# V as the stationary operand of the weighted sum, the division moved behind it, and a reordered tail of the attention

## The edit

The weighted sum has V as the stationary operand and the probabilities as the moving one, so that its result comes out with features on the partitions. The division by the softmax denominator then works on that result: GpSimd spreads the reciprocals over 64 columns for each head, TensorE transposes them, ScalarE copies them out of PSUM and VectorE multiplies. The weighted sum, this transpose and the transposes of the probabilities stand in one run on TensorE. The projection of a pair's queries is cut in two halves, one iteration apart. The halo's scores go ahead of the last pair's scores, and half of the first embedding matmuls ahead of both. In the first norm, EPS is added on VectorE instead of GpSimd, the first gate matmuls no longer wait for the low part of their operand, and one copy on ScalarE goes behind the normalisation.

```diff
             def weigh_v(j):
                 pe.wait_ge(v_ok, 1)
-                if j >= 1:
-                    pe.wait_ge(o_ok, j)
+                if j >= 2:
+                    pe.wait_ge(o_lo, j - 1)
...
+                for t, first, end in ((1, 0, TOK), (0, 0, P), (2, P, TOK)):
+                    slots = slice(1, 3) if t == 1 else slice(t * 3 // 2, t * 3 // 2 + 1)
                     for h in range(KV):
-                        for kt in range(2):
-                            last = pe.matmul(bank[B_PV][:, (b * KV + h) * HD:(b * KV + h + 1) * HD],
-                                             probT[:, b, kt, h, :], v[:, b + kt, h * HD:(h + 1) * HD],
-                                             start=kt == 0, stop=kt == 1, skip_group_check=True)
+                        last = pe.matmul(bank[B_PV[j % 2]][h * HD:(h + 1) * HD, first:end], v[:, t, h * HD:(h + 1) * HD],
+                                         probT[:, slots, h, :], start=t == 1, stop=t == 2, skip_group_check=True)
-            def turn_o(j):
...
-                    last = pe.transpose(bank[B_OT][:, b * P:(b + 1) * P], o_tok[:, b, :], ident[:, :])
+            def turn_rden(j):
+                pe.wait_ge(rden_spread, j + 1)
                 for b in range(TB):
+                    last = pe.transpose(bank[B_PV[j % 2]][:, TOK + b * P:TOK + (b + 1) * P],
+                                        rden_b[:, j % 2, b].rearrange("p h d -> p (h d)"), ident[:, :])
+                last.then_inc(rden_turned, 1)
...
+            project_q(1, 0, KT // 2)
             for j in range(PAIRS - 1):
                 scores(j)
                 if j == 0:
                     turn_v()
-                if j >= 2:
-                    turn_o(j - 2)
-                project_q(j + 1)
+                project_q(j + 1, KT // 2, KT)
+                if j + 2 < PAIRS:
+                    project_q(j + 2, 0, KT // 2)
+                else:
+                    for k in range(2):
+                        embed(0, 0, k)
                 if j >= 1:
                     weigh_v(j - 1)
+                    turn_rden(j - 1)
                 turn_prob(j)
+            halo_scores()
             scores(PAIRS - 1)
-            halo_scores()
-            turn_o(PAIRS - 3)
+            embed(0, 1, 0)
             weigh_v(PAIRS - 2)
-            for k in range(2):
-                embed(0, 0, k)
+            turn_rden(PAIRS - 2)
             turn_prob(PAIRS - 1)
             halo_turn_prob()
-            turn_o(PAIRS - 2)
+            embed(0, 1, 1)
             halo_weigh_v()
             weigh_v(PAIRS - 1)
             halo_turn_o()
-            for k in range(2):
-                embed(0, 1, k)
-            turn_o(PAIRS - 1)
+            turn_rden(PAIRS - 1)
...
+            def rden_out(j):          # ScalarE
+                sc.wait_ge(rden_turned, j + 1)
+                copy(rdenT[:, :], bank[B_PV[j % 2]][:, TOK:2 * TOK]).then_inc(rdenT_ok, 1)
+            def divide_o(j):          # VectorE
+                pv = bank[B_PV[j % 2]]
+                ve.wait_ge(rdenT_ok, j + 1)
+                ve.tensor_tensor(pv[:, 0:TOK], pv[:, 0:TOK], rdenT[:, :], ALU.mult).then_inc(o_ok, 1)
+            def spread_rden(j):       # GpSimd
+                gp.wait_ge(rden_ok, j + 1)
+                gp.tensor_copy(rden_b[:, j % 2], rden[:, j % 2].unsqueeze(3).to_broadcast([P, TB, KV, HD])).then_inc(rden_spread, 1)
+            for j in range(PAIRS - 1):
+                spread_rden(j)
+                if j < PAIRS - 2:
+                    lows(UNIT["q", 3] + j, UNIT["q", 4] + j)
...
+                if k == 0:            # gates: the products with the high part first
+                    pe.wait_ge(x1_hi, 1)
...
+                    pe.wait_ge(x1_lo, 1)
```

More of the change, by code:

```diff
@@ L136, in build @@
                                  [("zn", [P, TB, D], F32), ("gate", [P, TB, D], F32)])
-        prob, probT, y = share([("prob", [P, TB, KV, 2 * P], F32), ("probT", [P, TB, 2, KV, P], F32)],
+        prob, probT, y = share([("prob", [P, TB, KV, 2 * P], F32), ("probT", [P, 2 * TB, KV, P], F32)],
                                [("y", [P, TB, D], F32)])
@@ L145, in build @@
         v_first = new("v_first", [P, P])
-        o_tok = new("o_tok", [P, TB, KV * HD])
         ple = new("ple", [P, TB, D])
@@ L155, in build @@
         bqs = new("bqs", [P, PAIRS])
-        negm, smx, esink, den, rden = (new(n, [P, 2, TB, KV]) for n in ("negm", "smx", "esink", "den", "rden"))
+        negm, esink, den = (new(n, [P, 2, TB, KV]) for n in ("negm", "esink", "den"))
+        rden, rden_b = new("rden", [P, 2, TB, KV]), new("rden_b", [P, 2, TB, KV, HD])
+        rdenT = new("rdenT", [P, TOK])
         hprob, hprobT, hprobT_first = new("hprob", [P, KV, HK]), new("hprobT", [P, KV, HR]), new("hprobT_first", [P, KV, HR])
@@ L186, in build @@
         q_sum, q_hi, q_lo = sem("q_sum"), sem("q_hi"), sem("q_lo")
-        qk_ps, logits_ok, sink_arg, exps_ok = sem("qk_ps"), sem("logits_ok"), sem("sink_arg"), sem("exps_ok")
+        qk_ps, logits_ok, exps_ok, rden_ok = sem("qk_ps"), sem("logits_ok"), sem("exps_ok"), sem("rden_ok")
         esink_ok, prob_turned, probT_ok = sem("esink_ok"), sem("prob_turned"), [sem("probT_ok0"), sem("probT_ok1")]
-        pv_ps, o_ok, o_turned, o_hi, o_lo = sem("pv_ps"), sem("o_ok"), sem("o_turned"), sem("o_hi"), sem("o_lo")
+        rden_spread, h_read = sem("rden_spread"), sem("h_read")
+        pv_ps, rden_turned, rdenT_ok, o_ok, o_hi, o_lo = (sem("pv_ps"), sem("rden_turned"), sem("rdenT_ok"), sem("o_ok"),
+                                                          sem("o_hi"), sem("o_lo"))
         hq_zero, hq_ok = sem("hq_zero"), sem("hq_ok")
@@ L206, in build @@
         y_ve, stored = sem("y_ve"), sem("stored")
-        B_Q, B_QK, B_PT, B_PV, B_OT = (0, 1), (2, 3), (4, 5), 6, 7
-        B_O, B_X1, B_PLE, B_HALO = (0, 1), (1, 2), (2, 3), 3
+        B_Q, B_QK, B_PT, B_PV, B_V, B_VT = (0, 1), (2, 3), (4, 5), (6, 7), 6, 7
+        B_H, B_HS = 0, (0, 6)
+        B_O, B_X1, B_PLE, B_HALO = (0, 1), (1, 2), ((1, 1), (2, 3)), 3
         def rows_bank(b, half):
@@ L325, in tokens, with project_q @@
                 return [lambda k, i=i: x[i][:, k, first:first + n] for i in range(2)]
-            def project_q(j):
-                if j == 1:
-                    pe.wait_ge(k_lo, 1)
-                if j >= 2:
-                    pe.wait_ge(q_lo, j - 1)
-                stationary(UNIT["q", j], q_bank(j)[:, 0:NQ], tokens(xs, NK - NQ, NQ))
+            def project_q(j, first, end):
+                if first == 0:
+                    if j == 1:
+                        pe.wait_ge(k_lo, 1)
+                    if j >= 2:
+                        pe.wait_ge(q_lo, j - 1)
+                    if j >= 1:
+                        pe.wait_ge(*low_done(UNIT["q", j]))
+                if j == 0:
+                    return stationary(UNIT["q", 0], q_bank(0)[:, 0:NQ], tokens(xs, NK - NQ, NQ))
+                x, w = tokens(xs, NK - NQ, NQ), split[UNIT["q", j] % SPLIT]
+                for k in range(first, end):
+                    last = mm3(q_bank(j)[:, 0:NQ], [blocks(w[i])[:, k, :] for i in range(2)], [x[i](k) for i in range(2)],
+                               k == 0, k == KT - 1)
+                if end == KT:
+                    last.then_inc(w_used, 1)
             def scores(j):
@@ L354, in turn_v @@
                 for i in range(TB + 1):
-                    pe.transpose(bank[B_OT][:, i * P:(i + 1) * P], v_tmp[:, HALO + i * P:HALO + (i + 1) * P], ident[:, :])
-                pe.transpose(bank[B_OT][0:HALO, HALF - P:HALF], v_tmp[:, 0:HALO], ident[:, :]).then_inc(v_turned, 1)
+                    pe.transpose(bank[B_VT][:, i * P:(i + 1) * P], v_tmp[:, HALO + i * P:HALO + (i + 1) * P], ident[:, :])
+                pe.transpose(bank[B_VT][0:HALO, HALF - P:HALF], v_tmp[:, 0:HALO], ident[:, :]).then_inc(v_turned, 1)
             def turn_prob(j):
@@ L406, in halo_turn_prob @@
                 for h in range(KV):
-                    pe.transpose(bank[B_Q[0]][:, h * HR:(h + 1) * HR], hprob[0:HR, h, HALO:HK], ident[0:HR, 0:HR])
+                    pe.transpose(bank[B_H][:, h * HR:(h + 1) * HR], hprob[0:HR, h, HALO:HK], ident[0:HR, 0:HR])
                 for h in range(KV):
-                    last = pe.transpose(bank[B_Q[0]][0:HALO, (KV + h) * HR:(KV + h + 1) * HR], hprob[0:HR, h, 0:HALO],
+                    last = pe.transpose(bank[B_H][0:HALO, (KV + h) * HR:(KV + h + 1) * HR], hprob[0:HR, h, 0:HALO],
                                         ident[0:HR, 0:HR])
@@ L416, in halo_weigh_v @@
                     s = slice(h * HD, (h + 1) * HD)
-                    pe.matmul(bank[B_Q[1]][0:HR, s], hprobT[:, h, :], v[:, 0, s], start=True, stop=False,
+                    pe.matmul(bank[B_H][0:HR, TOK + h * HD:TOK + (h + 1) * HD], hprobT[:, h, :], v[:, 0, s], start=True, stop=False,
                               skip_group_check=True)
```

(176 more changed lines are left out.)

26 lines of the change are left out of this document (7 added, 19 removed).

## What the kernel has to compute

```python
# one decoder layer: attention, norm, gated embedding + conv FFN, norm
qkv = x @ w_qkv + b_qkv                       # 16 heads of 64, 2 key/value heads
logits = q k^T / 8 - slope * dist             # window of 128 keys, blocks of 128 queries
m = max(max(logits), sink)
pexp = exp(logits - m)
denom = sum(pexp) + exp(sink - m)
out = (pexp / denom) @ v
x = layer_norm(ALPHA * x + out @ w_o)
ple = (p @ ple_w) * sigmoid(x @ ple_gate_w + ple_gate_b)
x = layer_norm(ALPHA * x + conv_ffn(x) + ple)
```

## The kernel as it stood

| | before |
|---|---|
| median of 3 runs | 337.72 us (336.54 to 338.6) |
| profiled execution | 336.34 us |
| span in the profile, slowest core (core 6) | 334.6 us |
| spans of the eight cores | 330.7 to 334.6 us |
| granted TensorE clock of core 6, mean | 0.985 |
| TensorE busy with matmuls | 320.7 us, 96% |
| VectorE, ScalarE, GpSimd busy | 66%, 53%, 58% |
| chain that ended last: share of TensorE | 88% |

### One profiled run, no edit

The page is one execution under the profiler, slowest core; times in us unless marked ns, Lnnn a source line. Parts: engine busy times, 40 slices in busy tenths (PEclk is TensorE's granted clock), DMA queues, the critical chain, the costliest instruction groups (busy, mean ns, idle before and its releaser), DMA issues.

```text
span 334.6 us, 5981 instructions; the slowest of 8 cores (330.7 to 334.6 us)
## 1 busy us (share of the span) xinstructions
PE 320.7 (96%) x2277; PEld 296.7 (89%) x2277; DVE 221.6 (66%) x400; ACT 178.0 (53%) x324; POOL 193.8 (58%) x96
## 2 busy tenths in 40 slices
PE   8699999999999899998999999999999999999992
PEld 8398999997999688897999999999999999999981
DVE  2445977777697645558555669669669669653465
ACT  4546665674831642985555555555555555555500
POOL 1144632340793152679998666666666666698900
PEclk9879999999999999999999999999999999999997
DMA  7996623111449418545665555555555555553003
GB/s 162 283 339 192 237 75 115 65 63 66 136 144 246 168 60 317 170 145 190 196 192 181 190 188 191 188 190 188 190 188 188 191 188 190 189 199 117 2 0 125
DMA packets 17052, 55.57 MB, mean 166 GB/s; under 512 B 2032, under 2 KB 3200, under 8 KB 17024
## 3 DMA queue, kind: packets, MB, share of 16 engines
q1 hardware_dynamic: 17024, 55.19, 49.0%
HBM read 54.13 MB, written 1.05 MB: 165 GB/s over the span
## 4 chain that ended last, share of the span: by engine, by line
PE 88%; DVE 3%; DMA 2%; ACT 2%; SPq 2%; issue 1%; DVEq 1%; ACTq 0%
PE bank L304 26%; PE bank L306 26%; PE bank L305 26%; PE bank L379 4%; DMA raw<-w_qkv 2%; PE bank L344 2%; PE bank L366 2%; SPq L269 1%; DVE w2l L805 1%; PE bank L390 1%; PE bank L463 1%; PE bank L480 1%; DVE prob L828 1%; SPq L272 0%; ACT L782 0%
## 5 line engine op out<-in xcount | busy, mean ns | idle before, releaser
L771 ACT ACTIVATE tap<-bank,cols 128x256 f32<-128x256 f32 x44 | 24.9, 565 | 67.5 <-PE bank L306 67.5
L1128 POOL TENSOR_TENSOR w3l<-raw,w3h 128x1024 fp32r<-128x1024 f32 x14 | 35.6, 2545 | 27.7 <-ACT w3h L620 27.7
L1065 DVE SCALAR_TENSOR_TENSOR tap<-bank,cols,tap 128x256 f32<-128x256 f32 x44 | 21.2, 482 | 44.6 <-ACT tap L771 44.1
L1128 POOL TENSOR_TENSOR w0l<-raw,w0h 128x1024 fp32r<-128x1024 f32 x13 | 33.2, 2558 | 28.2 <-ACT w0h L620 28.2
L1128 POOL TENSOR_TENSOR w1l<-raw,w1h 128x1024 fp32r<-128x1024 f32 x14 | 41.1, 2935 | 14.6 <-ACT w1h L620 14.6
L1128 POOL TENSOR_TENSOR w4l<-raw,w4h 128x1024 fp32r<-128x1024 f32 x13 | 39.1, 3011 | 7.5 <-ACT w4h L620 7.5
L306 PE MATMUL bank<-x1h,w4l 128*128 128x258 f32 x88 | 25.0, 284 | 0.0
L304 PE MATMUL bank<-x1h,w4h 128*128 128x258 f32 x88 | 24.9, 282 | 0.0
L305 PE MATMUL bank<-x1l,w4h 128*128 128x258 f32 x88 | 24.8, 282 | 0.0
L805 DVE TENSOR_TENSOR w2l<-raw,w2h 128x1024 fp32r<-128x1024 f32 x10 | 24.4, 2439 | 0.0
L1067 DVE SCALAR_TENSOR_TENSOR bank<-bank,cols,tap 128x256 f32<-128x256 f32 x44 | 21.7, 493 | 3.7 <-issue 0.4
(11 more groups left out here) (330 smaller groups left out, 1113.5 us busy)
## 6 DMA issues: line engine op xcount, KB each, us to landing
raw<-w_up SPq DMA_DIRECT2D x44, 512.0 KB, 4.6
raw<-w_down SPq DMA_DIRECT2D x22, 512.0 KB, 4.1
raw<-w_o SPq DMA_DIRECT2D x8, 512.0 KB, 3.2
raw<-w_gate SPq DMA_DIRECT2D x8, 512.0 KB, 5.4
raw<-w_qkv SPq DMA_DIRECT2D x7, 512.0 KB, 9.5
x_raw<-xT SPq DMA_DIRECT2D x8, 193.0 KB, 6.3
raw<-w_qkv SPq DMA_DIRECT2D x6, 256.0 KB, 8.2
raw<-w_ple SPq DMA_DIRECT2D x2, 512.0 KB, 4.9
```

The costliest lines, as they stand in the source:

```text
L771: sc.activation(tap[a][:, :], up_bank(kind, f)[:, HALO:NQ], ACT.Identity, scale=cols[:, c + 2:c + 3], bias=cols[:, c + 3:c + 4]).then_inc( ...
L1065: ve.scalar_tensor_tensor(tap[a][:, :], src[:, 1:1 + TOK], cols[:, c + 1:c + 2], tap[a][:, :], ALU.mult, ALU.add)
L1128: gp.tensor_tensor(w[1][:, :], raw[u % RAW][:, :], f32(w[0][:, :]), ALU.subtract).then_inc(w_lo_gp, 1)
```

## A guess before measuring

The prediction took TensorE to bound the attention. Gains of 4 us (sum), 1 us (transposes) and 0.5 us (norm), less 0.7 us after the last pair, made 4.8 us: 333.0 us, 8 times in 10 between 328.5 and 337.0.

## Timing with the edit

Faster: a run takes 1.2% less time than it did.

The kernel became faster: 333.21 us median against 337.13 us, both over four runs. The ratio is 0.9878, with a 95% interval of 0.984 to 0.9916, so 2.8 to 5.4 us.

What follows compares the result with a forecast made beforehand.

Steps and rivals of the forecast that it cites:

- TensorE bounds the attention: Attention pairs: TensorE's matmuls follow one another with hardly an idle stretch, so a pair is worth what its TensorE work costs.
- Partial overlap, 1.2 us, 4 us in eight pairs: Weighted sum: two heads writing different partition halves overlap partly, 1.73 to 1.2 us; 0.5 us for each of eight pairs.
- In one run the transposes cost 0.22 instead of 0.37 us, 1 us in seven pairs, as part of it is the change of type: Transposes between scores and projection: moved beside other fp32 work, they cost some 0.22 instead of 0.37 us, saving 1 us.
- Norm, 0.5 us: First norm: gate matmuls no longer wait for the 0.41 us subtraction; 0.5 us saved with the moved copy.
- After the last pair, 0.7 us more: Weighted sum to output projection: the embedding no longer covers this path; copy, product, copy and subtraction in sequence cost 0.7 us.
- GpSimd late by 0.5 us in each of seven pairs: Next pair's weights late behind GpSimd's spreading, and halves not overlapping: 341 us; slower by over 0.5% had chance 0.12.

## Afterwards

### Why the prediction was right, and where it was not

The prediction was 333.0 us, in a range of 328.5 to 337.0 us, for faster; the kernel took 333.21 us. That the two agree to 0.2 us is in part luck: the forecast was a gain of 4.8 us from a median of 337.72 us, the measurement is a gain of 4.1 us (2.8 to 5.4) from 337.13 us, and the terms of the sum erred both ways. The main cause is the weighted sum on TensorE, 1.73 us a pair before and 1.02 us after, because the two heads of a pair write different halves of the partitions and their products overlap: in the trace each pass of one head starts 0.01 us behind the same pass of the other. Two runs show it. With the same products ordered head by head, the sum took 1.50 us, a pair 6.72 instead of 6.23 us and the kernel 336.31 us. With both heads written to one half, the sum took 1.88 us, a pair 7.10 us and the kernel 337.55 us in a single run, against 337.2 us for the old kernel. And with half of the old sum left out of the old kernel, nothing else touched, a pair fell from 6.78 to 6.04 us and the time fell from 337.2 to 331.73 us: the sum did lie on the path.

The Trainium skill, page "TensorEngine Tiling (Array Packing)", section "When to Use Tiling", names this step: where the moving operand has 64 columns, swap it with the stationary one and use two column tiles. The trace agrees for fp32: 1.02 us against 1.88 us without the second tile, with both heads in one half.

Point by point:

- "TensorE bounds the attention": right. In the two variants of the new kernel that made only the sum dearer, by 0.48 and 0.86 us, a pair grew by 0.49 and 0.87 us.
- "Partial overlap, 1.2 us, 4 us in eight pairs": the mechanism was right, the term too small. The overlap is whole, not partial: from the first start of the sum to the last it is 0.82 us, against 1.68 us with both heads in one half. With the 0.20 us from the last start to the transposes behind it the sum took 1.02 us, which is 5.7 us gross in eight pairs.
- "In one run the transposes cost 0.22 instead of 0.37 us, 1 us in seven pairs, as part of it is the change of type": this step failed. Before, they added 0.20 us between scores and projection; the 0.37 us of the chain included a step from the 64-row scores to a full array that is paid without them too (0.21 us to the next start in the new kernel). In the new place they take 0.27 us. With the transposes put back between scores and projection a pair took 6.22 instead of 6.23 us. The run of fp32 work bought nothing. What the new form did add is the step into the 64-column products, 0.21 instead of 0.12 us, and out of them, some 0.07 us: 0.16 us a pair, so that 0.55 of 0.71 us were kept. That shape and not type costs it rests on the old trace, where fp32 followed fp32r at 0.12 us.
- "Norm, 0.5 us": right, 0.59 us from the start of the output projection to the first gate matmul. In the trace the gate matmul starts at 111.80 us, beside the subtraction at 111.75 us and not behind it. What each of the three edits in the norm was worth wasn't measured by itself.
- "After the last pair, 0.7 us more": too small. That stretch lost the 1.49 us embedding that moved ahead and should have lost 1.42 us more by two cheaper sums; it got shorter by 1.69 us in all, so 1.2 us were eaten. The path that the 0.7 us were for shows as only 0.57 us from the last transposes to the output projection, where two transposes take 0.27 us in a pair. Not foreseen were waits of 0.33 us for the last pair's exponentials and 0.40 us for the halo's. The rest isn't accounted for. The halo's maximum now stands ahead of the last pair's logits on VectorE, and the logits ahead of the exponentials; that this order is the cause is read from the timeline, not tried.
- "GpSimd late by 0.5 us in each of seven pairs", the way to a slower time: it happened twice, 0.35 and 0.55 us, in the first two pairs, the second time directly behind a spreading of 0.40 us. In the old kernel TensorE waited there once, 0.65 us for the queries.

So the errors went both ways. The forecast was 4.8 us; from the start of the key projection to the first gate matmul the profiled cores show 2.71 us (five pairs) + 0.20 (after the last scores) - 0.15 (up to the third pair's scores, without the half projection moved there) + 0.59 (norm) = 3.35 us. Those are two executions; the measured ratio of all of them stands for 4.1 us, with an interval of 2.8 to 5.4 us.

### What to carry to other kernels

When a product has only 64 moving columns, make the small operand stationary, let two such products write different halves of the partitions, and let neighbours in program order alternate between the halves: here the same work cost 1.02 us a pair so, 1.50 us head by head and 1.88 us in one half. Read the price of an inserted block as the difference between the starts around it with and without it, not as the chain's share for its line, which holds steps that are paid anyway. And count a saving only for the rounds in which the engine that sets them doesn't wait: five full pairs kept 2.71 us here, while the stretches at both ends, with the other three sums, kept 0.05 us together (0.20 - 0.15).

### What the runs showed of the hardware that was not expected

- A wait can cost more than its length. In the run with the transposes put back, TensorE stood 1.74 us waiting for the halo and was busy for 1.31 us of the 3 us from 75 to 78 us; from about 80 to 86 us the granted clock was 0.50 (1.2 GHz), and a sum took 1.91 instead of 1.02 us. In the new kernel, with waits of 0.33 and 0.40 us in that place, the clock stayed at 1.00. That run was 3.3 us slower than the new kernel with the same time for a pair: by the end of the wait it was 1.1 us late, by the first gate matmul 3.4 us. On all eight cores the fall came right behind the wait, and the one core whose stretch at 0.50 was half as long lost 1.4 us less. The wait wasn't shortened by itself, so that it brought the clock down is read from that order, not tried.
- A stationary operand of 64 columns without a partner is no gain: 1.88 us for 1,024 moving columns a pair with both heads in one half, against 1.73 us for 512 moving columns behind 128-column operands in the old form.
- The two halves don't keep program order between them. With the heads one after the other, the trace has the second head's first pass at 58.812 us, ahead of three passes of the first head (58.915, 59.025 and 59.134 us) that stand before it in the program.
